# Gates, products and the differential norm of a four-branch layer moved into its attention loop

**Trace summary.** How to read it: one execution, slowest core, us unless ns; L and a number is a source line. 1 busy time by engine, 2 the same in 40 slices (tenths; PEclk the granted TensorE clock), 3 DMA queues, 4 the chain that set the end, 5 groups by cost and what they waited for, 6 DMA issues and landing times.

```text
span 2837.5 us, 42203 instructions
## 1 busy us (share of the span) xinstructions
PE 2802.3 (99%) x16826; PEld 2464.2 (87%) x16826; DVE 1876.8 (66%) x2023; ACT 1249.5 (44%) x1159; POOL 63.6 (2%) x113
## 2 busy tenths in 40 slices
PE   7999999999999999999999999999999999999998
PEld 6888888888889988888888888888888888888996
DVE  8566555577665688877777455675555765657686
ACT  5354456633454445544444333433334343434442
POOL 0000000000000000000000000000000000000100
PEclk9999999999999999999999999999999999999999
DMA  6654444455456565555555555555554466556853
GB/s 246 224 209 158 157 147 162 161 181 193 165 178 238 198 224 187 192 179 190 183 187 185 217 193 192 204 184 181 189 183 172 171 203 206 191 198 214 284 213 133
DMA packets 94110, 544.20 MB, mean 192 GB/s; under 512 B 11149, under 2 KB 25614, under 8 KB 33584
## 3 DMA queue, kind: packets, MB, share of 16 engines
q1 hardware_dynamic: 84768, 511.01, 51.0%
q0 software_dynamic: 9232, 31.57, 3.0%
HBM read 523.57 MB, written 23.04 MB: 193 GB/s over the span
## 4 chain that ended last, share of the span: by engine, by line
PE 96%; DVE 2%; ACT 1%; DMA 1%; issue 0%; SPq 0%; DVEq 0%; ACTq 0%
PE gemm L494 48%; PE gemm L497 24%; PE mix L494 7%; PE mix L497 3%; PE gemm L489 2%; PE gemm L487 2%; PE gemm L488 2%; PE mix L487 1%; PE mix L488 1%; PE mix L489 1%; PE mix L756 1%; PE mix L594 1%; DVE wlo L1396 0%; ACT whi L959 0%; DMA raw<-wstream 0%
## 5 line engine op out<-in xcount | busy, mean ns | idle before, releaser
L494 PE MATMUL gemm<-HX,whi 128*128 128x512 f32 x5600 | 1972.4, 399 | 4.1 <-DVE arena L1421 2.0
L497 PE MATMUL gemm<-HX,wlo 128*128 128x256 f32 x5600 | 1513.3, 280 | 0.0
L959 ACT ACTIVATE whi<-raw 128x2048 fp32r<-128x2048 f32 x470 | 899.0, 1914 | 1297.7 <-DMA raw<-wstream 1295.1
L1396 DVE TENSOR_TENSOR wlo<-raw,whi 128x2048 fp32r<-128x2048 f32 x470 | 1076.1, 2290 | 331.3 <-ACT whi L959 330.5
L494 PEld LDWEIGHTS gemm<-HX,whi 128*128 128x128 f32 x5600 | 1036.2, 188 | 233.4 <-issue 5.0
L497 PEld LDWEIGHTS gemm<-HX,wlo 128*128 128x128 f32 x5600 | 1057.5, 189 | 29.5 <-issue 0.7
L1421 DVE TENSOR_REDUCE arena<-gemm 128x256 f32<-128x512 f32 (+1 forms) x173 | 119.5, 691 | 306.9 <-PE gemm L494 306.7
L494 PE MATMUL mix<-ACTX,whi 128*128 (+1 forms) x528 | 189.8, 399 | 0.0
L497 PE MATMUL mix<-ACTX,wlo 128*128 (+1 forms) x528 | 146.3, 281 | 0.0
L494 PEld LDWEIGHTS mix<-ACTX,whi 128*128 128x128 f32 x528 | 98.5, 188 | 23.7
L487 PE MATMUL gemm<-OH,whi 128*128 128x256 f32 x384 | 108.7, 283 | 0.0
(11 more groups left out here) (350 smaller groups left out, 2330.0 us busy)
## 6 DMA issues: line engine op xcount, KB each, us to landing
raw<-wstream SPq DMA_DIRECT2D x470, 1024.0 KB, 4.8
scratch<-gate_scratch POOLq DMA_DIRECT2D x12, 512.0 KB, 5.1
gate_scratch<-scratch SPq DMA_DIRECT2D x32, 128.0 KB, 4.7
GL<-gate_scratch POOLq DMA_DIRECT2D x8, 512.0 KB, 5.4
gate_scratch<-arena SPq DMA_DIRECT2D x32, 128.0 KB, 4.7
bias_scratch<-row_scratch POOLq DMA_DIRECT2D x21, 192.0 KB, 5.3
btile<-bias_scratch POOLq DMA_DIRECT2D x21, 128.0 KB, 2.4
XT<-xT SPq DMA_DIRECT2D x4, 512.0 KB, 9.0
```

The costliest lines, as they stand in the source:

```text
L494: return pe.matmul(bank.rearrange("p (c t) -> p c t", c=2), whi[slot][:, w], mx, start=first, stop=last)
L497: return pe.matmul(bank[:, 0:T], wlo[slot][:, w], mh, start=False, stop=False)
L959: f(whi[slot][:, :], raw[slot][:, :], ACT.Copy).then_inc(s["hi_ready"], 1)
L1396: tt(wlo[slot][:, :], raw[slot][:, :], whi[slot][:, :].bitcast(F32), ALU.subtract).then_inc(s["lo_ready"], 1)
```

**Starting point.**

| | us |
|---|---|
| median of 3 runs | 2839.66 (2837.57 to 2841.52) |
| the profiled execution | 2839.24, span 2837.5 |
| TensorE (PE) busy | 2802.3, 99% of the span |
| VectorE (DVE) busy | 1876.8, 66% |
| ScalarE (ACT) busy | 1249.5, 44% |
| chain that ended last | PE 96%, DVE 2%, ACT 1%, DMA 1% |

**Task.**

```python
p = rms_norm(x, norm_w) @ w_in
(z, gate, dsa_qkv, idx_q, idx_k, idx_w, fox_qkv, fox_f, diff_qkv, dil_qkv) = jnp.split(p, IN_OFFSETS, axis=-1)
...
out = sweep_blocks(block, seq)                            # in differential_attention
return rms_norm(out, subln_w) * (1.0 - lambda_init)
...
branches = (o_dsa, o_fox, o_diff, o_dil)                  # 4 heads of 128 each
for b in range(N_BRANCHES):
    y = branches[b].reshape(bsz, seq, BRANCH_WIDTH).astype(x.dtype) * jax.nn.silu(z_parts[b])
    term = jax.nn.sigmoid(g_parts[b]) * (y @ w_branch[b])
    merged = term if merged is None else merged + term
return (x + merged @ w_out).astype(x.dtype)
```

**Change tried.** Sigmoid of `z` is done after heads 3 and 4 of the loop, into tiles whose contents are no longer needed, and the multiply to silu after heads 4 and 5. Each branch's product and its high and low parts get a place of their own, in the order 0, 3, 2, 1 (branch 0 is sparse, 3 dilated, 2 differential, 1 forgetting). The square, the sums, the root and the reciprocals of the differential norm are done beside the heads of the forgetting branch. After the loop remain the two multiplies of that norm, the products of branches 2 and 1 and their parts. GpSimd waits for all four products before it reads gates back, and TensorE waits for `y_l` 1 before the first branch and 4 before the second.

```diff
--- before.py
+++ after.py
@@ -319,6 +319,16 @@
         def tiles(a, b):
             return A[:, a:b, :].rearrange("p a t -> p (a t)")
 
+        Y_ORDER = (0, 3, 2, 1)
+
+        def z_tiles(b):
+
+            return tiles(58 + 4 * b, 62 + 4 * b)
+
+        def z_gate(b):
+
+            return (tiles(4, 8), tiles(8, 12), tiles(48, 52), tiles(52, 56))[b]
+
         def foxb(h):
 
             return (SCR[:, 1152:1536], SCR[:, 1536:1920], SCR[:, 3456:3840], tiles(74, 76)[:, 0:SEG])[h]
@@ -463,12 +473,10 @@
                 bias((R_DSA, R_DIL, R_DIFF)[k // HEADS2] + k % HEADS2, i)
 
 
-            pool.wait_ge(s["y_f"], 1)
+            pool.wait_ge(s["y_f"], 4)
             for i in range(-7, 4 * N_Y2 - 2):
                 beside(B_Y2 + i)
                 n, k = (i + 7) // 4, (i + 7) % 4
-                if n == 1 and k == 0:
-                    pool.wait_ge(s["y_l"], 1)
                 if k == 0 and n < 4:
                     for r in range(4):
                         pool.wait_ge(gate_out[r], (8 + 4 * n + 4) * 16)
@@ -917,6 +925,11 @@
                 if i + 1 < 4 * HEADS2:
                     scores(i + 1)
                 advance(1)
+                if i == 3 * HEADS2:
+                    pe.wait_ge(s["head_sq"], 4)
+                    for b in range(2):
+                        ins = pe.matmul(M[:, 4 + b, :], ones, SCR[:, b * 512:b * 512 + 512], start=True, stop=True)
+                    ins.then_inc(s["head_ss"], 1)
                 pe.wait_ge(s["att_ptc"], HEADS + i + 1)
                 if i:
                     pe.wait_ge(s["att_out"], HEADS + i)
@@ -924,16 +937,12 @@
                 v = A[:, b0 + 8 + h, :]
                 pe.matmul(M[:, 3, 0:T], v[:, 0:P], pt[:, 0:T], start=True, stop=False)
                 pe.matmul(M[:, 3, P:T], v[:, P:T], pt[:, T:SEG], start=False, stop=True).then_inc(s["att_o"], 1)
-            advance(2)
-            pe.wait_ge(s["head_sq"], 4)
-            for b in range(2):
-                ins = pe.matmul(M[:, 4 + b, :], ones, SCR[:, b * 512:b * 512 + 512], start=True, stop=True)
-            ins.then_inc(s["head_ss"], 1)
             advance(B_Y2 - at[0])
-            pe.wait_ge(s["y_l"], 1)
 
             for i in range(4 * N_Y2):
                 n = B_Y2 + i
+                if i in (0, N_Y2):
+                    pe.wait_ge(s["y_l"], 4 if i else 1)
                 pe.wait_ge(s["lo_ready"], n + 1)
                 if i >= 2:
                     pe.wait_ge(s["y2_out"], i - 1)
@@ -1329,6 +1338,12 @@
                 if h % 2:
                     advance(1)
             advance(TOPK_STEPS)
+
+            def y_high(b):
+
+                act.wait_ge(s["y_f"], Y_ORDER.index(b) + 1)
+                f(YH[:, 4 * b:4 * b + 4, :], A[:, 58 + 4 * b:62 + 4 * b, :], ACT.Copy).then_inc(s["y_h"], 1)
+
             def exps(i):
                 act.wait_ge(s["att_max"], HEADS + i + 1)
                 for c in range(2 if i // HEADS2 == 2 else 1):
@@ -1349,23 +1364,25 @@
                 advance(1)
                 act.wait_ge(s["att_o"], HEADS + i + 1)
                 f(A[:, b0 + i % HEADS2, :], M[:, 3, 0:T], ACT.Copy).then_inc(s["att_out"], 1)
-            act.wait_ge(s["att_out"], HEADS + 4 * HEADS2)
-            f(SCR[:, 0:1024], tiles(24, 28), ACT.Square).then_inc(s["head_sq"], 1)
-
-            act.wait_ge(s["evac_done"], use(B_G2))
-            for b in range(4):
-                f(tiles(12 * b + 4, 12 * b + 8), tiles(58 + 4 * b, 62 + 4 * b), ACT.Sigmoid).then_inc(s["z_sig"], 1)
+                if i in (HEADS2 - 1, HEADS2):
+
+                    act.wait_ge(s["evac_done"], use(B_G2))
+                    for b in ((0, 1) if i == HEADS2 - 1 else (2, 3)):
+                        f(z_gate(b), z_tiles(b), ACT.Sigmoid).then_inc(s["z_sig"], 1)
+                if i == 2 * HEADS2:
+                    y_high(0)
+                if i == 3 * HEADS2 - 1:
+                    act.wait_ge(s["att_out"], HEADS + 3 * HEADS2)
+                    f(SCR[:, 0:1024], tiles(24, 28), ACT.Square).then_inc(s["head_sq"], 1)
+                if i == 3 * HEADS2:
+                    y_high(3)
+                    act.wait_ge(s["head_ss"], 4)
+
+                    f(SCR[:, 0:1024], M[:, 4:6, :].rearrange("p a b -> p (a b)"), ACT.Sqrt,
+                      bias=cst[:, C_EPS:C_EPS + 1], scale=1.0 / P).then_inc(s["head_rstd"], 1)
             advance(2)
-            act.wait_ge(s["head_ss"], 4)
-
-            f(SCR[:, 0:1024], M[:, 4:6, :].rearrange("p a b -> p (a b)"), ACT.Sqrt,
-              bias=cst[:, C_EPS:C_EPS + 1], scale=1.0 / P).then_inc(s["head_rstd"], 1)
-            advance(3)
-            for b in range(2):
-                act.wait_ge(s["y_f"], b + 1)
-                f(YH[:, 8 * b:8 * b + 8, :], A[:, 58 + 8 * b:66 + 8 * b, :], ACT.Copy).then_inc(s["y_h"], 1)
-                if b == 0:
-                    advance(1)
+            y_high(2)
+            y_high(1)
             advance(B_Y2 - 2 - at[0])
             gate(2, SCR, (0, 1))
             advance(1)
@@ -1986,6 +2003,21 @@
                 me.link(max_rows(smax[:, 0:n, 1], e2[:, :, T:SEG]))
                 ts(st[:, 0:2 * n], st[:, 16:16 + 2 * n], -1.0, None, ALU.mult).then_inc(s["att_max"], 1)
 
+            def silu(b):
+                dve.wait_ge(s["z_sig"], b + 1)
+                me.mark(tt(z_tiles(b), z_tiles(b), z_gate(b), ALU.mult))
+
+            def gated_out(b, heads):
+
+                me.hold()
+                dve.wait_ge(s["att_out"], HEADS + heads)
+                tt(z_tiles(b), z_tiles(b), tiles(12 * b, 12 * b + 4), ALU.mult).then_inc(s["y_f"], 1)
+
+            def y_low(b):
+                dve.wait_ge(s["y_h"], Y_ORDER.index(b) + 1)
+                w = slice(4 * b, 4 * b + 4)
+                tt(YL[:, w, :], A[:, 58 + 4 * b:62 + 4 * b, :], YH[:, w, :].bitcast(F32), ALU.subtract).then_inc(s["y_l"], 1)
+
             logits(0)
             for i in range(4 * HEADS2):
                 kind, n, E = stretch(i)
@@ -2004,35 +2036,30 @@
                 if i + 1 < 4 * HEADS2:
                     logits(i + 1)
                 advance(1)
-            advance(2)
-            dve.wait_ge(s["head_rstd"], 4)
-            for b in range(2):
-                me.mark(dve.reciprocal(SCR[:, b * 512:b * 512 + 512], SCR[:, b * 512:b * 512 + 512]))
-                advance(1)
+                if i in (HEADS2, HEADS2 + 1):
+                    silu(2 * (i - HEADS2))
+                    silu(2 * (i - HEADS2) + 1)
+                if i == HEADS2 + 2:
+                    gated_out(0, HEADS2)
+                if i == 2 * HEADS2:
+                    gated_out(3, 2 * HEADS2)
+                if i == 2 * HEADS2 + 1:
+                    y_low(0)
+                if i == 3 * HEADS2:
+                    y_low(3)
+                if i in (3 * HEADS2 + 1, 3 * HEADS2 + 2):
+                    b = i - 3 * HEADS2 - 1
+                    dve.wait_ge(s["head_rstd"], 4)
+                    me.mark(dve.reciprocal(SCR[:, b * 512:b * 512 + 512], SCR[:, b * 512:b * 512 + 512]))
             me.hold()
             me.link(stt(tiles(24, 28), tiles(24, 28), vec[:, V_SUB:V_SUB + 1], SCR[:, 0:1024], ALU.mult, ALU.mult))
             me.link(ts(tiles(24, 28), tiles(24, 28), 1.0 - lambda_init, None, ALU.mult))
-
-            dve.wait_ge(s["att_out"], HEADS + 4 * HEADS2)
-            dve.wait_ge(s["z_sig"], 4)
-            zt = [tiles(58 + 4 * b, 62 + 4 * b) for b in range(4)]
-            for b in range(4):
-                me.mark(tt(zt[b], zt[b], tiles(12 * b + 4, 12 * b + 8), ALU.mult))
-                if b == 1:
-                    advance(1)
-            me.hold()
-            for b in range(4):
-                ins = tt(zt[b], zt[b], tiles(12 * b, 12 * b + 4), ALU.mult)
-                if b % 2:
-                    ins.then_inc(s["y_f"], 1)
-                    advance(1)
-            for b in range(2):
-                dve.wait_ge(s["y_h"], b + 1)
-                w = slice(8 * b, 8 * b + 8)
-                ins = tt(YL[:, w, :], A[:, 58 + 8 * b:66 + 8 * b, :], YH[:, w, :].bitcast(F32), ALU.subtract)
-                if b == 0:
-                    advance(1)
-            ins.then_inc(s["y_l"], 1)
+            gated_out(2, 3 * HEADS2)
+            advance(1)
+            gated_out(1, 4 * HEADS2)
+            advance(1)
+            y_low(2)
+            y_low(1)
             advance(B_Y2 - at[0])
 
             def gated(i):
```

**Effect.** About level: a run takes 0.19% less time than it did.

The kernel after takes 2835.24 us (median of 20 runs, 2833.07 to 2835.88), the kernel before 2839.89 us in the same comparison: a ratio of 0.9981, 95% interval 0.9975 to 0.9987, about 4.65 us faster.

The account below looks back on a forecast made before the run. TensorE was taken to bound the kernel where the change acts, so only its stalls could be won: 2839.7 - 2.8 (stalls) - 1.7 (clock) = 2835.2 us, range 2832.6 to 2838.8.

Parts of the forecast that it names:

- The sum: Whole kernel: 2839.7 less 2.8 (stalls) less 1.7 (clock) gives 2835.2 us.
- TensorE's two stalls behind the attention loop: Behind the loop, TensorE waits 2.0 and 0.8 us for VectorE to empty a PSUM bank; both were to go.
- 1.7 us for the clock: After the 2.0 us stall, granted clock 0.61 for 3.00 us and 0.86 for 4.00 us loses 1.7 us more.
- Work moved off the other engines won nothing by itself; only stalls counted: Behind the loop: work merely moved off that stretch gains nothing; only TensorE's stalls there can be won.
- The room in the loop: Attention loop: VectorE has about 2.2 us free a block; a reciprocal delays one evacuation about 1 to 2 us, unnoticed by TensorE.
- GpSimd's reads of the gates: GpSimd's gate reads will not come later; no size given.
- at most one norm, one product or two low parts: Behind the loop, the most VectorE work claimed to stand between evacuations after the change.
- The step that failed: Behind the loop: VectorE late because 3.35 us reciprocals, silu multiplies and 2.35 us product pairs are packed between evacuations.
- ScalarE's table loads: ScalarE gets a few more table loads and has room for them; no time was put on them.

**Why the prediction was right in size and wrong in the cause.**

**The size was right.** I forecast 2835.2 us and 2835.24 us was measured (0.9981 of before, interval 0.9975 to 0.9987). The sum took off TensorE's two stalls behind the attention loop, 2.0 and 0.8 us, and 1.7 us for the clock that fell after the first. Such a sum comes out for any change that ends both stalls, whatever made VectorE late; that this change also ended the wait which I had not seen was luck. After the change TensorE waits for nothing there and the granted clock stays 1.00. The stretch from the last attention product to the first branch matmul shrank by 6.6 us, of which 2.0 us are sums of the norm that merely went into the loop: 4.6 us net.

**Work moved off the other engines won nothing by itself; only stalls counted.** That step held. VectorE is as busy as before over the kernel (1876.6 against 1876.8 us), ScalarE a little more (1255.5 against 1249.5 us), and the time fell.

**The room in the loop was there.** I expected a reciprocal of 3.35 us to make one evacuation late without TensorE noticing. The trace after shows an evacuation right behind the reciprocal's block, without idle time before it, and the next waiting 1.57 us for TensorE again, and no wait of TensorE from 2300 to 2650 us. GpSimd's reads of the gates came no later, as forecast: the first is at 2595.18 us against 2600.41 before. I had said that at most one norm, one product or two low parts would stand between evacuations behind the loop; in fact the norm's two multiplies and one product stand together (1.28, 0.69 and 1.23 us), still without a stall.

**The step that failed is why VectorE was late.** I put it down to reciprocals, silu multiplies and products packed between evacuations, all of it VectorE's own work. It left out the idle time between them, in which VectorE waited for ScalarE. Two runs show that this decides:

- With ScalarE alone changed, so that it made one more weight block's high part before it waited for the first products, and VectorE's program untouched, the kernel took 2834.76 us (0.998, interval 0.9971 to 0.9989): the full gain, no stall.
- With the norm's reciprocals alone moved into the loop, VectorE no longer behind when it came to silu, the kernel took 2840.59 us (1.0003, interval 0.9994 to 1.0012) and TensorE still stalled 2.4 and 2.0 us.

**The main cause is a crossed wait of two engines that each work in program order, on top of VectorE's run of silu and products.** In the kernel before ScalarE waited 8.47 us for the first two products, copied them for 1.92 us and only then spent 1.90 us on the weight block's high part, without any wait for its data. VectorE, which needed that high part next, sat idle for 3.18 us, then made the low part, 2.29 us, and two more products, 2.35 us, and only then emptied the bank. TensorE stood 2.0 us. Before the second stall the same came again, with 3.17 us. Taking away these two idle times is enough, as the run with ScalarE alone changed shows. The full change takes them away too: it moves half of the products into the loop, puts one product of 1.2 us instead of two before an evacuation, and has ScalarE make the high parts of two blocks before it copies the products behind the loop, which by then are ready. With all that but the norm back behind the loop, the kernel took 2833.08 us (0.9981, interval 0.9972 to 0.999), so the norm's move brought nothing. Whether the moved work would have been enough with ScalarE's old order is not shown.

**The loop itself is not needed for most of the gain.** With all the work left behind the loop but laid out over more blocks, and ScalarE one block further before its wait, as the products come a block later too, the kernel took 2835.75 us (0.9986, interval 0.9977 to 0.9995); there the crossed waits of 3.19 and 3.18 us came back, but met a VectorE less late, and cost TensorE 0.7 us.

**The clock.** In the kernel before, the granted clock was 0.61 for 3 us and 0.86 for 4 us after TensorE had stood 2.0 us, so a part at the lower of its two levels, 1.2 GHz, and the rest at 2.4 GHz. With the stalls taken away by ScalarE's order alone the stretch behind the loop shrank from 80.4 to 75.5 us: 4.9 us, of which 2.8 are stalls and 2.1 are left for the clock and what lies between the records. So a term of 1.7 us fits the total, but it did not stand beside the second stall as I had summed it. With the reciprocals alone moved into the loop the first stall was 2.0 us again, the clock then stayed 1.00, and the second stall was 2.4 us, not 0.8. VectorE's evacuations that ended the two stalls were as far apart in both kernels, 8.27 and 8.28 us. A TensorE at the lower clock thus came later to the second evacuation and waited less for it: 0.8 + 1.7 is about 2.4. I read this from the rows; no run was made for it.

The Trainium skill, TensorE: Matmul & The Clock Gate, section "HAM oscillation — how this bites in real kernels", tells of a matmul kernel whose clock falls again because it waits for DMA between bursts. The kernel before agrees in kind, with 2.0 us of standing and then 0.61; the kernel with the norm moved shows that a stall of 2.0 us does not always bring the fall.

**ScalarE's table loads.** The change adds switches between function tables, 46 loads against 42, of 1.28 us each in the trace; TensorE had no wait in that stretch, so they cost nothing. The Trainium skill, ScalarE: Activation LUTs, section "What ACT_TABLE_LOAD costs", gives about 1283 ns for the load, and the trace's mean is 1283 ns. The section adds about 1380 ns of drain to every switch, 2.66 us in all. The trace does not agree with that: in the kernel after, the copy before a load ends at 2338.63 us and the sigmoid behind it starts at 2339.94 us, 1.3 us for the switch.

**What to carry to other kernels.**

When TensorE waits for an engine that looks overloaded, read the idle brackets of that engine just before the wait: two idle times of 3.2 us in VectorE, each named as a wait for ScalarE, were worth the whole 4.65 us of a large rearrangement, and one more step of ScalarE's streaming work ahead of its wait removed both. Where two engines hand data both ways, let each do the work that the other will need next before it blocks on the other. Here the stalls went away when the crossed wait was broken, and all but 0.7 us of them when the work was only spread; so undo the parts of a change one by one, the order of the waits among them, before the larger part is credited.

**What the runs showed that I had not expected.**

- Moving 6.7 us of reciprocals away from VectorE ahead of two stalls shortened neither of them (2.0 and 0.8 us before, 2.0 and 2.4 us then), and the time stayed within its interval: 2840.59 against 2839.75 us. VectorE had been on time and fell behind in the norm's multiplies, silu and the products.
- The granted clock does not follow from the length of a stall alone. A stall of 0.7 us left it at 1.00. One of 2.0 us was followed by 0.61 for 3 us in the kernel before, but by 1.00 until the next stall in the kernel with the norm moved. There the second stall, of 2.4 us, was followed by 0.85 from 2616 to 2620 us and 0.89 from 2620 to 2630 us.
- Runs of one kernel scatter by over 2 us, more than the longer of the two stalls: the kernel after ran from 2833.07 to 2835.88 us. Its profiled run got through the stretch from 1700 to 1800 us with 579 matmul records against 568 before, at the same granted clock of 1.00. The run with ScalarE's order alone changed also had 579 there, but from 1800 to 1850 us TensorE waited 2.1 us for VectorE in one place, where in the kernel after it waited 0.2 us. What gives these 2 us stays open.
